# Both gate projections of a gated merge as block products of tokens that are normalised in place

## What was changed

The merge's two gate projections are computed in eight units of two output tiles of gate_a (m = 0) and of gate_b (m = 1). In a unit each gate is a 2 x 2 block problem (input channels in two halves of 8 blocks, tokens in the halves TA and TB, output tiles 2u and 2u+1) with seven products of 8 matmuls. The weights' sums (`gsum12`, `gsum34`) and the additions of products (`gadd`) are VectorE's, the copies of partial products out of the accumulating bank (`gsnap`) ScalarE's. y_a and y_b of the unit follow its products. For the seven products the tokens must be normalised: `xnorm` writes x times gain times 1/rms over `xg`, phase by phase, in the GLU stages 2 to 5, with 1/rms of the phase copied to PSUM bank 2 (`rcopy`), so that the GLU banks for the gates are two in place of three. What is computed from a normalised phase needs no multiplication by 1/rms any more: a_h and a_b are copied from PSUM, and the GLU gate goes from PSUM straight to the sigmoid. The sums of tokens are made in stage 6 of mixer A and at the start of the merge. The convolution begins in GLU stage 4, two parts in stages 4 and 5, and its last part comes after a_c of mixer A's stage 0, not after a_h. Loads of W_o's residual tiles come later, since their buffers are used by the merge.

```diff
-    for c in range(KC):
-        plan.append(("ga", c))
-        if c % 2 == 0:
-            plan.append(("ya", c // 2))
-        plan.append(("gb", c))
-        if c % 2 == 0:
-            plan.append(("yb", c // 2))
+    for s in range(KC // 2):
+        for c in (2 * s, 2 * s + 1):
+            plan += [("ga", c), ("gb", c)]
...
+    gS1, gS2 = [reg(O_VP + 16384 + 8192 * i, 8192, BF16).rearrange("p (k t) -> p k t", k=8) for i in range(2)]
+    gS4 = reg(O_S + 32768, 8192, BF16).rearrange("p (k t) -> p k t", k=8)
+    g11, g12, g22, g21 = [[reg(O_S + o + 2048 * m, 2048) for m in range(2)] for o in (8192, 12288, 16384, 20480)]
+    gt1, gt2, gt4 = [[reg(O_S + o + 2048 * m, 2048, BF16) for m in range(2)] for o in (24576, 28672, 0)]
...
+    PH = {j: {3: (1, 0, 2, 3), 4: (2, 0, 1, 3), 5: (3, 0, 1, 2)}.get(j, (0, 1, 2, 3)) for j in range(3, NJ)}
+    order += [(j, h) for j in range(3, NJ) for h in PH[j]]
+
+    def normed(j, h):
+        return j >= 3 + h
+
+    RAW = [n for n, (j, h) in enumerate(order) if not normed(j, h)]
...
-                if n >= 3:
-                    e.wait_ge(gg_dve, n - 2)
+                if n >= 2:
+                    e.wait_ge(*gfree(n - 2))
             w = wt(("gg", j), 16)
             for kc in range(4 * q, 4 * q + 4):
+                if j == 3 + h:
...
-            for h in range(NP):
+            h0 = PH[j][0]
+            gg(j, h0)
+            if j < 6:
+                gv(j, h0)
+            for h in PH[j][1:]:
                 gg(j, h)
-            for h in range(NP):
+            if j in (4, 5):
+                conv_b(2 * j - 8)
+            if j >= 6:
+                gv(j, h0)
+            for h in PH[j][1:]:
                 gv(j, h)
-            if j == 3:
-                conv_b(0)
-            conv_b(j - 2)
+            if j > 3:
+                conv_b(2 * j - 7 if j < 6 else j - 2)
         conv_b(6)
...
             if j == 0:
                 e.wait_ge(gv_dve, 32)
-                conv_b(7)
...
+            if j == 0:
+                conv_b(7)
...
+        def gate_products(u):
+
+            for m in range(2):
+                if u:
+                    e.wait_ge(*afree(u - 1, m))
+                e.wait_ge(*wl(u, m)[0])
+                b11, b21, b12, b22 = wpair(u, m)
+                mm(e, abank(u, m)[:, :], [(b11[:, k, :], xh(k, TA)) for k in range(8)]).then_inc(w_p, 1)
+            for m in range(2):
+                if u:
+                    e.wait_ge(f_c11, 2 * u - 1 + m)
+                b11, b21, b12, b22 = wpair(u, m)
+                mm(e, bbank(m)[:, :], [(b21[:, k, :], xh(8 + k, TA)) for k in range(8)]).then_inc(w_p, 1)
+            for m in range(2):
+                e.wait_ge(f_n1, 2 * u + m + 1)
+                e.wait_ge(w_t2, 2 * u + m + 1)
+                if u == 0:
+                    e.wait_ge(a_s2, 1)
+                cont(abank(u, m), [(wk(u, gt2[m])[:, k, :], gS2[:, k, :]) for k in range(8)]).then_inc(w_p, 1)
+            for m in range(2):
+                if u:
+                    e.wait_ge(f_c12, 2 * u - 1 + m)
+                e.wait_ge(w_t1, 2 * u + m + 1)
+                mm(e, cbank(m)[:, :], [(wk(u, gt1[m])[:, k, :], gS1[:, k, :]) for k in range(8)]).then_inc(w_p, 1)
+            for m in range(2):
+                e.wait_ge(f_n2, 2 * u + m + 1)
+                e.wait_ge(w_t3, 2 * u + m + 1)
+                if u == 0:
+                    e.wait_ge(a_s3, 1)
+                b11, b21, t3, b22 = wpair(u, m)
+                cont(abank(u, m), [(t3[:, k, :], xh(k, TB)) for k in range(8)]).then_inc(w_p, 1)
+            for m in range(2):
+                e.wait_ge(f_n3, 2 * u + m + 1)
+                e.wait_ge(w_t4, 2 * u + m + 1)
+                cont(abank(u, m), [(wk(u, gt4[m])[:, k, :], xh(8 + k, TB)) for k in range(8)]).then_inc(w_p, 1)
+            for m in range(2):
+                e.wait_ge(f_c22, 2 * u + m + 1)
+                if u == 0:
+                    e.wait_ge(a_s4, 1)
+                b11, b21, t3, b22 = wpair(u, m)
+                cont(cbank(m), [(b22[:, k, :], gS4[:, k, :]) for k in range(8)]).then_inc(w_p, 1)
+
+        def cont(b, pairs):
+            for i, (l, rh_) in enumerate(pairs):
+                r = e.matmul(b[:, :], lhsT=l, rhs=rh_, start=False, stop=(i == len(pairs) - 1), skip_group_check=True)
+            return r
+
+        e.wait_ge(ab_dve, 16)
+        for u in range(NG):
+            gate_products(u)
+            e.wait_ge(*loaded(("ya", u)))
+            e.wait_ge(*loaded(("yb", u)))
+            if u == 0:
...
+            wa, wb = wt(("ya", u), 16), wt(("yb", u), 16)
+            for k, (ci, tt) in enumerate(GC):
+                i = 4 * u + k
+                if i:
+                    e.wait_ge(ya_dve, i)
+                mm(e, bank[6][:, :], [(wa[:, 8 * ci + q, :], yaT[:, q, half[tt]]) for q in range(8)]).then_inc(ya_full, 1)
+                if i:
+                    e.wait_ge(yb_dve, i)
+                mm(e, bank[7][:, :], [(wb[:, 8 * ci + q, :], vT[:, q, half[tt]]) for q in range(8)]).then_inc(yb_full, 1)
...
-                loads_after(("gv", j + 1))
+                loads_after(("gv", min(j + 2, 7)))
...
+        for u in range(NG):
+            loads_after(("gb", 2 * u))
+            loads_after(("gb", 2 * u + 1))
+            for k, (ci, tt) in enumerate(GC):
+                i = 4 * u + k
                 e.wait_ge(ya_dve, i + 1)
                 e.wait_ge(yb_dve, i + 1)
                 if i == 0:
                     e.wait_ge(d_vs, 16 * NJ)
                     e.wait_ge(l_nm, 1)
-                e.tensor_tensor(out=mT[:, c, half[tt]], in0=t1[i % 2], in1=t2[i % 2], op=ALU.add).then_inc(s_m, 1)
-            loads_after(("gb", c))
+                g = (g11, g22, g21, g12)[k]
+                e.tensor_tensor(out=mT[:, 2 * u + ci, half[tt]], in0=g[0], in1=g[1], op=ALU.add).then_inc(s_m, 1)
+            loads_after(("yb", u))
...
+        def rcopy(h):
+
+            if h:
+                e.wait_ge(x_n, 16 * h)
+            e.wait_ge(x_inv, h + 1)
+            e.activation(out=bank[2][:, 0:TP], in_=rq[:, h, :], func=AF.Copy).then_inc(x_rp, 1)
+
         def sig_b(j, h):
             n = nb(j, h)
-            e.wait_ge(gg_dve, n + 1)
+            if normed(j, h):
+                e.wait_ge(gg_full, n + 1)
...
+            if j < 6:
+                rcopy(j - 2)
+            for h in PH[j]:
                 sig_b(j, h)
+            if j in (4, 5):
+                evict_b(2 * j - 8)
             umask(j)
-            if j == 3:
-                evict_b(0)
-            evict_b(j - 2)
+            if j > 3:
+                evict_b(2 * j - 7 if j < 6 else j - 2)
         evict_b(6)
 
...
+        def gsnap(u, m, p, to, done, k):
+
+            e.wait_ge(w_p, WP[p, u, m])
+            if u:
+                e.wait_ge(s_m, 4 * u - 3 + k)
+            e.activation(out=to[m], in_=abank(u, m)[:, :], func=AF.Copy).then_inc(done, 1)
+
+        def gsig(u, m, t, full, done):
+            e.wait_ge(full, 2 * u + m + 1)
+            e.activation(out=t[m], in_=t[m], func=AF.Sigmoid).then_inc(done, 1)
+
+        for u in range(NG):
+            for m in range(2):
+                gsnap(u, m, 1, g11, f_n1, 0)
+            for m in range(2):
+                gsig(u, m, g11, f_c11, f_s11)
+            for m in range(2):
+                gsnap(u, m, 6, g12, f_n2, 3)
+            for m in range(2):
+                if u == 0:
+                    e.wait_ge(c3_dve, NJ)
+                gsnap(u, m, 7, g22, f_n3, 1)
+            for m in range(2):
+                gsig(u, m, g22, f_c22, f_s22)
+            for m in range(2):
+                e.wait_ge(w_p, WP[4, u, m])
+                if u:
+                    e.wait_ge(s_m, 4 * u - 1)
+                e.activation(out=g21[m], in_=abank(u, m)[:, :], func=AF.Sigmoid).then_inc(f_s21, 1)
+            for m in range(2):
+                gsig(u, m, g12, f_c12, f_s12)
...
+            if normed(j, h):
+                return
...
+        def xnorm(h, k0, k1):
+
+            e.wait_ge(x_rp, h + 1)
+            for kc in range(k0, k1):
+                e.scalar_tensor_tensor(out=xg[:, kc, h, :], in0=xT[:, h, kc, :], scalar=prm[:, P_G + kc:P_G + kc + 1], in1=bank[2][:, 0:TP],
+                                       op0=ALU.mult, op1=ALU.mult).then_inc(x_n, 1)
+
         for h in range(3):
             glu(2, h)
+            xnorm(0, 2 * h, 2 * h + 2)
         xinv(3)
         for j in range(3):
             gate_b(j, 3)
             glu(j, 3)
+            xnorm(0, 6 + 3 * j, 9 + 3 * j)
+        xnorm(0, 15, 16)
         for j in range(3, NJ):
-            for h in range(NP):
-                gate_b(j, h)
-            for h in range(NP):
-                glu(j, h)
+            h0, *hs = PH[j]
+            if j < 6:
+                p = j - 2
+                e.wait_ge(x_ga, 16)
+                gate_b(j, h0)
+                glu(j, h0)
+                xnorm(p, 0, 4)
+                for i, h in enumerate(hs):
+                    gate_b(j, h)
```

(148 more changed lines are left out.)

216 lines of the change are left out of this document (78 added, 138 removed).

## The program it belongs to

```
def rmsnorm(x, g):
    return x * rsqrt(mean(x * x, axis=-1) + EPS) * g

n = rmsnorm(h, g_mix)                                  # h: (8192, 2048)
a_h, a_b, a_c, glu_v, glu_g, gate_a, gate_b = split(n @ w_in)
                       # widths 1024 1024 1024 1024 1024 2048 2048
y_a = (a_b * causal_dwconv3(a_c * a_h, conv_a_w)) @ w_out_a
u   = (glu_v + bv) * sigmoid(glu_g + bg)
v   = silu(layernorm(causal_dwconv31(u) + conf_dw_b))
y_b = v @ w_pw_b + b_pw_b
m   = sigmoid(gate_a) * y_a + sigmoid(gate_b) * y_b    # the merge
h   = h + m @ w_o
h   = h + (silu(n2 @ w_gate) * (n2 @ w_up)) @ w_down   # n2 = rmsnorm(h)
...                                                    # embeddings gate, final rmsnorm
```

## Where the time went without the edit

| kernel before | |
|---|---|
| median of 3 runs | 1761.82 us (1761.1 to 1762.46) |
| the profiled execution | 1761.78 us, span of its slowest core 1760.2 us |
| PE (TensorE matmul) busy | 1716.9 us, 98% |
| DVE (VectorE) busy | 863.6 us, 49% |
| ACT (ScalarE) busy | 487.4 us, 28% |
| POOL (GpSimd) busy | 617.8 us, 35% |
| chain that ended last | PE 92%, DMA 3%, DVE 2% |
| granted TensorE clock, mean of the cores | 0.992 to 0.993 |

### Its profile

One profiled execution on the slowest core, in us unless ns is written; L12 is line 12 of the kernel. 1 busy time (PEld: TensorE's weight loads), 2 busy tenths in 40 slices (PEclk: granted clock), 3 DMA queues, 4 the chain that ended last, 5 costly groups with the idle time before them and its releaser, 6 DMA issues.

```text
span 1760.2 us, 27867 instructions; the slowest of 8 cores (1753.5 to 1760.2 us)
## 1 busy us (share of the span) xinstructions
PE 1716.9 (98%) x9130; PEld 891.7 (51%) x9130; DVE 863.6 (49%) x1330; ACT 487.4 (28%) x891; POOL 617.8 (35%) x615
## 2 busy tenths in 40 slices
PE   7899899999999999998999999999999999999997
PEld 6788555544444444443444444444444444444666
DVE  3432255532222222148745765674584575533675
ACT  4533003211111111122122222222232232246555
POOL 1389612111111113433222332342243233257333
PEclk9999999999999999999999999999999999999998
DMA  8765554734433336833544555454555454565523
GB/s 200 157 118 104 95 84 95 143 68 82 84 72 72 72 72 121 190 84 61 100 74 77 93 90 96 74 90 77 96 96 94 76 93 87 96 105 98 86 73 121
DMA packets 69114, 170.30 MB, mean 97 GB/s; under 512 B 23792, under 2 KB 30064, under 8 KB 68976
## 3 DMA queue, kind: packets, MB, share of 16 engines
q0 software_dynamic: 36864, 134.37, 43.7%
q1 hardware_dynamic: 31296, 33.36, 6.6%
q10 hardware_dynamic: 816, 0.79, 0.1%
HBM read 290.17 MB, written 12.65 MB: 172 GB/s over the span
## 4 chain that ended last, share of the span: by engine, by line
PE 92%; DMA 3%; DVE 2%; issue 1%; ACT 1%; SPq 1%; POOL 0%; POOLq 0%; DVEq 0%; ACTq 0%
PE bank L542 43%; PE bank L761 18%; PE bank L958 6%; PE bank L873 6%; PE bank L755 6%; PE bank L810 5%; PE bank L788 5%; PE bank L581 2%; DMA big<-x_ph 2%; DVE big L1694 1%; DMA big<-wflat 1%; DMA big<-u_way 0%; SPq L1952 0%; SPq L1967 0%; DVE big L1784 0%
## 5 line engine op out<-in xcount | busy, mean ns | idle before, releaser
L542 PE MATMUL bank<-big 128*128 128x512 bf16 (+5 forms) x4372 | 801.8, 343 | 7.5 <-DMA big<-u_way 4.7
L542 PEld LDWEIGHTS bank<-big 128*128 128x128 bf16 x4372 | 417.3, 99 | 376.8 <-issue 15.7
L761 PE MATMUL bank<-big 128*128 128x512 bf16 x1440 | 331.4, 381 | 7.0 <-DVE big L1786 7.0
L1392 ACT ACTIVATE big<-bank 128x512 f32<-128x512 f32 x228 | 135.8, 597 | 397.2 <-PE bank L761 311.3
L761 PEld LDWEIGHTS bank<-big 128*128 128x128 bf16 x1440 | 141.2, 98 | 178.8 <-issue 10.4
L1014 POOL DMA_DIRECT2D big<-wflat x253 | 140.4, 562 | 211.8 <-PE bank L542 101.4
L1100 POOL TENSOR_TENSOR big<-big 128x512 bf16<-128x512 f32 x32 | 40.4, 1263 | 270.0 <-DVE big L1680 270.0
L958 PE MATMUL bank<-big 128*128 128x384 bf16 (+1 forms) x768 | 119.0, 308 | 0.0
L1158 POOL TENSOR_TENSOR big<-big 128x512 f32<-128x512 f32 x64 | 80.6, 1268 | 102.7 <-DVE big L1751 80.9
L755 PE MATMUL bank<-big 128*128 128x512 bf16 x512 | 110.8, 379 | 0.0
L788 PE MATMUL bank<-big 128*128 128x512 bf16 x480 | 110.0, 379 | 0.0
(11 more groups left out here) (151 smaller groups left out, 1564.9 us busy)
## 6 DMA issues: line engine op xcount, KB each, us to landing
big<-wflat POOLq DMA_DIRECT2D x254, 512.0 KB, 7.5
big<-x_ph SPq DMA_DIRECT2D x16, 528.0 KB, 14.5
big<-x_res SPq DMA_DIRECT2D x16, 512.0 KB, 5.0
out<-big SPq DMA_DIRECT2D x8, 768.0 KB, 3.6
u_way<-big SPq DMA_DIRECT2D x8, 264.0 KB, 3.5
big<-u_way SPq DMA_DIRECT2D x64, 33.0 KB, 3.3
v_way<-big SPq DMA_DIRECT2D x8, 256.0 KB, 4.3
big<-v_way SPq DMA_DIRECT2D x64, 32.0 KB, 3.2
```

The source lines that it names most:

```text
L542: r = e.matmul(out, lhsT=l, rhs=rh, start=(i == 0), stop=(i == n - 1))
L761: r = e.matmul(abank(u, m)[:, :], lhsT=w[:, k, :], rhs=xs[:, k, :], start=False, stop=(k == nk(u) - 1), skip_group_check=True)
L1392: e.activation(out=to[m], in_=abank(u, m)[:, :], func=AF.Copy).then_inc(done, 1)
```

## On the chip

The kernel now needs 1.2% less time.

The changed kernel takes 1740.4 us (median of 4 runs) against 1761.5 us for the kernel before, beside which it ran: 21.1 us less. The ratio is 0.9879, with a 95% interval of 0.9864 to 0.9895.

The account below looks back on a forecast made before the run. TensorE was taken to set the pace wherever the change acts. 1761.8 - 27.6 (saved matmuls) - 4.7 (u_way wait) + 1 (small waits) + 4 (merge start) = 1734.5 us; forecast 1735 us, 8 in 10 between 1727 and 1749.

Parts of the forecast that it names:

- 5 us of new waits: 1 us of small waits in a GLU stage plus 4 us of TensorE idle at the start of the merge.
- The large term: Merge: 896 gate matmuls in place of 1,024; the 128 saved are worth 27.6 us, all on TensorE's path.
- the small ones: Outside the saved matmuls: 4.7 us gained at the convolution, 1 us and 4 us lost to new waits.
- the rival: GLU stages and merge: VectorE's program order becomes the limit, 42 us lost against 32 won, 1771 us; slower had chance 0.05.
- the 4.7 us to be gained at the convolution: Convolution moved one stage later, its last part behind another projection group: TensorE's 4.73 us wait for u_way should go.
- The late place of the last part of the convolution: Last convolution part behind another group of projections; with the one-stage delay, it should remove the 4.73 us u_way wait.
- The new wait at the start of the merge: Two token sums and four weight sums precede the last a_b copies: 2 to 6 us TensorE idle, 4 taken.
- The normalisations: 64 on VectorE at about 0.49 us, 31.6 us; sixteen fit a 14.4 us GLU stage, with 1 us for small waits.

## Afterwards

### Why the prediction was right, and what in it was not

The prediction was 1735 us (1727 to 1749), by a gain of 27.6 us in the merge, 4.7 us at the convolution, and 5 us of new waits. The time was 1740.4 us against 1761.5 us. The large term was right; the small ones, which were to cancel to 0.3 us lost ahead of the merge, came to 4.7 us lost there, and it is partly luck that two errors among them were of opposite sign.

**Main cause of the outcome: 128 matmuls fewer, right in mechanism and size.** The merge went from 331.6 us (1,536 matmuls of 0.216 us) to 304.05 us. With one of the seven products of each unit computed twice, so that the count is the old one, the kernel took 1766.5 us and its merge 331.7 us. TensorE is the limit of the merge at 0.216 us a matmul in both forms. VectorE's additional work fits: between 400 and 450 us it is busy 19 of 50 us, and TensorE has no wait inside the merge. Of the rival, in which VectorE's program order becomes the limit, little was seen: a single wait of 0.81 us at 64.8 us for one of the gate banks, of which there are now two in place of three, and none for weight tiles.

**The step that failed: the 4.7 us to be gained at the convolution, because TensorE's wait of 4.73 us for u_way should go.** The wait went and the gain did not come; the merge started 4.7 us later, not earlier. The prediction looked at who ended TensorE's wait (the load of the convolution's input, u_way) and not at who would end it next, GpSimd, which builds the convolution's diagonal blocks. GpSimd was already busy from 103 us to 204 us in the kernel before, at 14.9 us a convolution part. The change holds its first diagonal block until phase 0 of x is normalised, because the blocks' buffers lie over that phase: first block at 87.73 us in place of 76.03 us. TensorE then waited for blocks, 4.4 us, and for ScalarE between them, 1.2 us, and ran at a granted clock of 0.75 and 0.74 in the two stretches of 10 us from 170 us. With GpSimd's running sums cut to 8 columns in the changed kernel (the LayerNorm's statistics incomplete) it took 1729.4 us, 11 us less; with the same cut the kernel before gained some 2 us (ratio 0.9988). In the median of the cores the two gains are 9.3 and 2.8 us. So GpSimd took back some 7 us of the change in the core in the middle and some 10 us in the kernel's time. With both cuts the change is worth 31 us in time but 27.8 us in the core in the middle, hardly more than the merge's 27.6 us: whether the wait for u_way would have given its 4.7 us with GpSimd out of the way is not settled.

That the shared memory is the cause was shown in two steps. With the first four parts of the convolution put back to their old places, and nothing else, the kernel took 1738.3 us, the median of its cores went from 1734.8 to 1732.6 us, and GpSimd still started at 87.9 us. With each block besides waiting only for the part of phase 0 that it overwrites, no core waited for a block and the median of the cores was 1725.7 us, as with the sums cut. The kernel's time came out at 1738.4 us all the same, since one core waited 9.99 us for u_way.

**The late place of the last part of the convolution**, to which the prediction gave part of the 4.7 us, is worth some 1 to 2 us: with it alone put back the kernel took 1740.7 to 1743.3 us.

**The new wait at the start of the merge was over-sized: 4 us predicted, 1.1 us measured** (1.12 us before 355.11 us, for the last a_b copy). The prediction had two token sums and four weight sums stand ahead of the last a_b copies and hold them up. They did not: VectorE was through with them and sat idle 2.22 us for TensorE's last a_b product before that copy, and the 1.12 us are the copy itself, 0.69 us, and what lies around it. The sums were also shorter: a token sum of 4,096 elements took 2.29 us, where I had scaled the time of 1,024 by four and so counted a fixed share four times, and a weight sum 0.69 us, where I had allowed up to 1.22 us. This error and part of the other cancel: 3 us less here, some 7 us more at the convolution.

**The normalisations** (0.48 us against 0.49 us predicted) did not hold TensorE up: from 66.6 us, before the first of them, to 170 us it had one idle gap, 0.2 us, which ScalarE ended. Their price was the memory that they keep from GpSimd.

**The clock.** In the changed kernel TensorE paused four times between 170 and 179.4 us, and the granted clock was at its lower level for part of the time from 170 to 190 us (0.75 in the mean); in the kernel before it fell likewise around the 4.73 us wait (0.70 from 180 to 190 us). Of the 9.5 us that the changed kernel spent more on this stretch than with GpSimd's sums cut, 5.3 us are waits and 4.2 us the same 176 matmuls at the lower clock (22.84 us in place of 18.62 us). The Trainium skill, page "TensorE: Matmul & The Clock Gate", section "HAM oscillation — how this bites in real kernels", describes such a penalty paid on top of the waits that trigger it, for a kernel with one longer wait ahead of each group of matmuls. The trace agrees that it comes on top; its pauses were of 0.95 to 1.97 us with short groups of matmuls between them.

### What to carry to other kernels

When a change makes a buffer live longer, look for every engine that takes over that memory: its start moves, and an engine that is busy without a gap afterwards moves everything behind it. Before counting the end of a wait as a gain, ask which producer comes next; here it was a helper engine at 14.9 us a part. And read the spans of all cores: the kernel's time is its slowest core's, and a mended path can be right on seven cores and hidden by an eighth.

### What was not expected of the hardware

A few short pauses cost more than their sum: 5.6 us of pauses between 170.7 and 179.4 us, with 30 short matmuls between them, came with 4.2 us lost to the lower clock. With the convolution in its old order and GpSimd early, the landing of u_way differed by core: one core waited 9.99 us for it with its DMA engines 95 to 100% busy, and the seven others of the same execution, as busy from 95 to 100 us, had no such wait.
